# Score and logit products placed between the products of input blocks, and an eighth expert weight tile held ahead

## The edit

Input block 3 is computed in parts between the score steps, and block 7 between the logit steps; blocks 4 to 6 stand between them, and the later blocks move up by one place. The order of the w_ada and w_in tiles, of ScalarE's evacuations and of a part of VectorE's work follows. act, glu, lin and sig become one buffer, which also serves as an eighth tile buffer for the first couple: its tile (pair 3, second expert) is asked for whole once the router's products are done, and the second couple's tiles are asked for by single tiles. Half of the products that gather the second couple's tokens move ahead of the first couple's w2 products.

```diff
-    ada_after = {2: 4, 5: 1, 6: 1, 7: 1, 8: 3, 11: 1, 13: 1, 16: 1, 17: 1, 18: 1, 19: 1}
+    ada_after = {2: 4, 7: 1, 8: 1, 9: 2, 10: 1, 11: 1, 12: 1, 13: 1, 16: 1, 17: 1, 18: 1, 19: 1}
...
-        act = sb("act", [P, KC, 2 * SLOTS], F32, moe)
-        glu = sb("glu", [P, KC, 2 * SLOTS], F32, moe)
-        lin = sb("lin", [P, KC, 2 * SLOTS], F32, moe)
-        sig = sb("sig", [P, KC, 2 * SLOTS], F32, moe)
+        hidden_work = sb("hidden_work", [P, 4, 2 * SLOTS * KC], F32, moe)
+        act, glu, lin, sig = (hidden_work[:, n, :].rearrange("p (k s) -> p k s", k=KC) for n in range(4))
...
+            if s == EXTRA + 1:
+                return hidden_work[:, :, :].rearrange("p a n -> p (a n)")
...
-        RING_TILES = EXPERT_RING + 1
-        HELD = 2 * RING_TILES
+        RING_TILES = EXPERT_RING + 2
+        HELD = RING_TILES + EXPERT_RING
...
+            sp.wait_ge(x2_ready, 8)
+            sp.wait_ge(rt_mm, 2)
+            expert_tile(1, 3, 1)
             sp.wait_ge(first_rows, 1)
-            tile_piece(3, 1, slice(0, 1024))
             tile_piece(4, 0, slice(0, 1024))
+            tile_piece(4, 1, slice(0, 1024))
             sp.wait_ge(first_rows, 2)
-            tile_piece(3, 1, slice(1024, 2048))
             tile_piece(4, 0, slice(1024, 2048))
+            tile_piece(4, 1, slice(1024, 2048))
             sp.wait_ge(tile_used, 1)
-            tile_piece(3, 1, slice(2048, 4096))
             tile_piece(4, 0, slice(2048, 4096))
+            tile_piece(4, 1, slice(2048, 4096))
             sp.wait_ge(first_rows, 3)
-            tile_piece(4, 1, slice(0, 2048))
             tile_piece(5, 0, slice(0, 2048))
+            tile_piece(5, 1, slice(0, 2048))
             sp.wait_ge(tile_used, 2)
-            tile_piece(4, 1, slice(2048, 4096))
             tile_piece(5, 0, slice(2048, 4096))
+            tile_piece(5, 1, slice(2048, 4096))
             sp.wait_ge(tile_used, 3)
-            expert_tile(1, 5, 1)
             expert_tile(2, 0, 0, 1)
+            expert_tile(3, 0, 1, 1)
             sp.wait_ge(tile_used, 4)
-            expert_tile(3, 0, 1, 1)
             expert_tile(2, 1, 0, 1)
-            sp.wait_ge(tile_used, 5)
-            expert_tile(3, 1, 1, 1)
-            with sp.Fori(1, PREV) as i:
-                pair_tiles(i, i * 2, i * 2 + 1, 2)
-                pair_tiles(i + 1, i * 2 + 2, i * 2 + 3, 0, 2)
-            for p, (g, q) in enumerate(END[2:], 2):
+            for used in range(5, 8):
+                sp.wait_ge(tile_used, used)
+                expert_tile(3, used - 4, 1, 1)
+                expert_tile(2, used - 3, 0, 1)
+            sp.wait_ge(tile_used, 8)
+            expert_tile(3, 4, 1, 1)
+            sp.wait_ge(tile_used, 9)
+            expert_tile(2, 5, 0, 1)
+            expert_tile(3, 5, 1, 1)
+            with sp.Fori(2, PREV) as i:
+                pair_tiles(i, i * 2, i * 2 + 1)
+            for p, (g, q) in enumerate(END):
...
-            for n in range(3, 6):
+            for n in range(3, 7):
                 evac_z(n)
+
+            zf = z[:, Z_F:Z_F + 2, :].rearrange("p a n -> p (a n)")
+            zq = z[:, Z_Q:Z_Q + 2, :].rearrange("p a n -> p (a n)")
+            le = level_e[:, :, :].rearrange("p h t -> p (h t)")
+            lx0 = level_x[:, 0, :, :].rearrange("p h t -> p (h t)")
+            lx1 = level_x[:, 1, :, :].rearrange("p h t -> p (h t)")
+            a.wait_ge(z_ready, 7)
+            step(nc.scalar.activation(le, zf, ACT.Abs))
+            step(nc.scalar.activation(le, le, ACT.Exp, scale=-1.0))
+            nc.scalar.activation(le, le, ACT.Ln, bias=1.0).then_inc(hg_exp, 1)
+            evac_z(7)
...
-            evac_z(6)
-            evac_z(7)
+            evac_z(8)
+            evac_z(9)
...
+            a.wait_ge(hg_lin, 1)
+            nc.scalar.activation(lx1, lx1, ACT.Exp, scale=-1.0).then_inc(hg_exp, 1)
+            a.wait_ge(z_ready, 9)
+            nc.scalar.activation(lx0, zq, ACT.Sigmoid).then_inc(hg_exp, 1)
...
-            for tt in range(TT):
-                v.wait_ge(av_mm, tt + 1)
-                after(ob_ready, tt + 1, V.tensor_tensor(
-                    relu[:, tt, :].rearrange("p (h d) -> p h d", h=ATT_H),
-                    ps[:, 4 + tt, :].rearrange("p (h d) -> p h d", h=ATT_H),
-                    small[:, 48 + 8 * tt:56 + 8 * tt].rearrange("p (h o) -> p h o", o=1).broadcast_to([P, ATT_H, ATT_D]), ALU.mult))
...
             step(V.tensor_copy(dec, le))
+            for tt in range(TT):
+                v.wait_ge(av_mm, tt + 1)
+                after(ob_ready, tt + 1, V.tensor_tensor(
+                    relu[:, tt, :].rearrange("p (h d) -> p h d", h=ATT_H),
+                    ps[:, 4 + tt, :].rearrange("p (h d) -> p h d", h=ATT_H),
+                    small[:, 48 + 8 * tt:56 + 8 * tt].rearrange("p (h o) -> p h o", o=1).broadcast_to([P, ATT_H, ATT_D]), ALU.mult))
+
             ada_tile(4, 0)
             ada_tile(4, 1)
...
-            rest = z[:, 6:8, :].rearrange("p a n -> p (a n)")
+            rest = gate_m[:, :]
...
+            def z_open(n):
+                _, full, at = tile_at("in", n)
+                pe.wait_ge(full, at)
+                pe.wait_ge(z_ready, n - 1)
+
+            def z_part(n, lo, hi):
+                w = tile_at("in", n)[0]
+                for m in range(lo, hi):
+                    j, k = m // KC, m % KC
+                    last = mm(ps[:, z_bank(n), T * j:T * j + T], w[:, k, P * j:P * j + P], hT[:, k, :], start=(k == 0), stop=(k == KC - 1))
+                if hi == 2 * KC:
+                    last.then_inc(z_mm, 1)
+
             for n in range(3):
                 z_block(n)
 
+            z_open(3)
+            z_part(3, 0, 4)
             pe.wait_ge(ik_ready, 1)
             pe.wait_ge(z_ready, 2)
             for u in range(8):
...
                               z[lo:lo + 64, Z_IQ + r // 2, T * j + tt * P:T * j + tt * P + P],
                               z[lo:lo + 64, Z_IK, 0:S], start=True, stop=True)
                 last.then_inc(score_mm, 1)
+                z_part(3, 4 + 3 * u // 2, 4 + 3 * (u + 1) // 2)
             ada(2)
-            for n in range(3, 6):
+            for n in range(4, 7):
                 z_block(n)
 
+            z_open(7)
+            z_part(7, 0, 4)
             pe.wait_ge(relu_ready, 8)
             pe.wait_ge(z_ready, 5)
             for u in range(8):
...
                               z[lo:lo + 64, Z_QB + r // 2, T * j + tt * P:T * j + tt * P + P],
                               z[lo:lo + 64, Z_KV, 0:S], start=True, stop=True)
                 last.then_inc(logit_mm, 1)
-            z_block(6)
-            z_block(7)
+                z_part(7, 4 + 3 * u // 2, 4 + 3 * (u + 1) // 2)
+            z_block(8)
+            z_block(9)
 
             pe.wait_ge(logit_ready, 8)
             for u in range(6):
...
                         last = mm(ps[:, 4 + tt, 64 * hd:64 * hd + 64], pT[:, tt + k, hd, :],
                                   z[:, Z_KV, T + 64 * k:T + 64 * k + 64], start=(k == 0), stop=(k == tt))
                 last.then_inc(av_mm, 1)
-            z_block(8)
+            z_block(10)
...
-            z_block(9)
             ada(3)
-            z_block(10)
             z_block(11)
...
-            def gather(n, bank=4):
+            def gather(n, bank=4, first=0, end=KC):
 
                 pe.wait_ge(pick_ready, n * 4 + 4)
-                for k in range(KC):
+                for k in range(first, end):
                     for tt in range(TT):
                         for part in range(3):
                             last = mm(ps[:, bank + k // 4, P * (k % 4):P * (k % 4) + P], h_parts[:, tt, part, d_cols(k)], pick[:, tt, :],
                                       start=(tt == 0 and part == 0), stop=(tt == 1 and part == 2))
-                last.then_inc(gather_mm, 1)
+                if end == KC:
+                    last.then_inc(gather_mm, 1)
 
             def into_tokens(n, bias=False):
 
...
                     pe.wait_ge(list_ready, 1)
                     pe.wait_ge(parts_ready, 2)
                     hidden(g, False)
+                    gather(1, 2, 0, KC // 2)
                     pe.wait_ge(act_ready, 1)
                     down(g, 0)
-                    gather(1, 2)
+                    gather(1, 2, KC // 2, KC)
```

More of the change, by code:

```diff
@@ L207, in build @@
         raw_full = [sem(f"raw_full{s}") for s in range(RING)]
-        expert_full = [sem(f"expert_full{s}") for s in range(EXPERT_RING + 1)]
+        expert_full = [sem(f"expert_full{s}") for s in range(EXPERT_RING + 2)]
         ada_used = sem("ada_used")
@@ L474, in expert_tile, with pair_tiles @@
                 sp.dma_start(expert_slot(s), src.rearrange("p e n -> p (e n)")).then_inc(expert_full[s], 16)
-            def pair_tiles(g, e_a, e_b, first=0, last=TILES):
-                for q in range(first, last):
+            def pair_tiles(g, e_a, e_b):
+                for q in range(TILES):
                     sp.wait_ge(tile_used, g * TILES + (q + 1 - EXPERT_RING // 2))
@@ L746, in _ @@
```

## The computation

```
h = rms_norm(x, norm_mix_w) * (1 + scale_m) + shift_m      # the six shifts, scales and gates: silu(c) @ w_ada + b_ada
z = h @ w_in                                               # 5320 columns, cut into the parts of two mixers and two gates
# sparse attention: score = sum over 8 index heads of iw * relu(iq . ik); the 64 best causal keys of each query;
#   logits = q . k / 8 + relative bias, softmax over the picked keys, times v
# HGRN2: gated linear recurrence with 4 heads, computed in levels of halves
x = x + gate_m * ((sigmoid(gate_a) * (y_a @ w_proj_a) + sigmoid(gate_b) * (y_b @ w_proj_b)) @ w_out)
h = rms_norm(x, norm_ffn_w) * (1 + scale_f) + shift_f
# 32 experts, the best 4 of each token: y = sum of gate * (swiglu(h @ w1[e] + b1[e]) @ w2[e] + b2[e])
x = x + gate_f * y
out = rms_norm(x, final_norm_w)
```

## The kernel as it stood

| | |
|---|---|
| device time, median of 3 runs | 1240.57 us (1238.81 to 1242.39) |
| the profiled execution's own time | 1238.3 us |
| its span | 1236.4 us |
| busy: TensorE / VectorE / ScalarE | 1126.8 / 392.5 / 194.2 us |
| mean granted TensorE clock | 0.969 of full |
| HBM read | 463.93 MB |
| data rate in the experts' steady stretch (600 to 900 us) | 431 GB/s, DMA engines 1.01 busy |
| TensorE's waits for raw_b and raw_ring tiles at L1897 | 55.4 and 24.8 us |
| TensorE's wait for act ahead of the first couple's w2 products (L1919) | 2.0 us |

### One profiled run, no edit

The page is one execution under the profiler, slowest core; times in us unless marked ns, Lnnn a source line. Parts: engine busy times, 40 slices in busy tenths (PEclk is TensorE's granted clock), DMA queues, the critical chain, the costliest instruction groups (busy, mean ns, idle before and its releaser), DMA issues.

```text
span 1236.4 us, 14479 instructions
## 1 busy us (share of the span) xinstructions
PE 1126.8 (91%) x5725; PEld 590.5 (48%) x5725; DVE 392.5 (32%) x830; ACT 194.2 (16%) x417; POOL 14.8 (1%) x27
## 2 busy tenths in 40 slices
PE   6999999999998998989898989898988989898997
PEld 5878899888333343434243433433343434342432
DVE  6486783534613030303030303122130303030424
ACT  3115423003111010102020201011010101010102
POOL 0110000000000000000000000000000000000000
PEclk8889999999999999999999999999999999999999
DMA  9995653785999999999999999999999999999995
GB/s 360 323 309 203 214 171 102 272 328 217 400 377 430 416 431 432 430 430 431 431 431 431 429 431 431 432 430 430 431 431 432 431 430 430 431 431 430 425 419 234
DMA packets 71066, 467.05 MB, mean 378 GB/s; under 512 B 8532, under 2 KB 33416, under 8 KB 45560
## 3 DMA queue, kind: packets, MB, share of 16 engines
q1 hardware_dynamic: 68384, 460.11, 90.2%
q0 software_dynamic: 1616, 6.23, 1.4%
q10 hardware_dynamic: 1032, 0.23, 0.1%
HBM read 463.93 MB, written 2.62 MB: 377 GB/s over the span
## 4 chain that ended last, share of the span: by engine, by line
PE 72%; DMA 25%; DVE 1%; issue 1%; SPq 1%; ACT 1%; DVEq 0%; ACTq 0%
DMA raw_b<-in_w_mlp_dram 23%; PE ps L1897 21%; PE ps L1919 18%; PE ps L1618 8%; PE ps L1877 5%; PE ps L1870 3%; PE ps L1929 3%; PE ps L1763 2%; PE ps L1629 2%; PE ps L1773 2%; DMA raw_ring<-in_w_ada_dram 2%; PE ps L1716 1%; PE ps L1614 1%; PE ps L1553 1%; SPq L474 1%
## 5 line engine op out<-in xcount | busy, mean ns | idle before, releaser
L1897 PE MATMUL ps<-raw_b,xs 128*64 128x512 f32 x1200 | 334.4, 607 | 32.7 <-DMA raw_b<-in_w_mlp_dram 32.7
L1897 PE MATMUL ps<-raw_ring,xs 128*64 128x512 f32 x816 | 263.3, 632 | 48.5 <-DMA raw_ring<-in_w_mlp_dram 24.8
L1919 PE MATMUL ps<-raw_ring,act 128*64 128x512 f32 x720 | 212.5, 595 | 2.0 <-DVE act L1379 2.0
L1897 PEld LDWEIGHTS ps<-raw_b,xs 128*64 128x64 f32 x1200 | 110.3, 140 | 170.6 <-issue 170.6
L1897 PEld LDWEIGHTS ps<-raw_ring,xs 128*64 128x64 f32 x816 | 86.8, 145 | 201.4 <-issue 201.4
L1395 DVE COPY hs_lin<-ps 128x512 f32<-128x512 f32 x16 | 11.1, 691 | 536.2 <-PE ps L1897 536.2
L1919 PEld LDWEIGHTS ps<-raw_ring,act 128*64 128x64 f32 x720 | 64.8, 137 | 134.9 <-issue 132.2
L1919 PE MATMUL ps<-raw_b,act 128*64 128x512 f32 x304 | 120.4, 595 | 0.0
L1618 PE MATMUL ps<-hT,raw_ring 128*128 128x256 f32 x480 | 105.5, 380 | 0.0
L1618 PEld LDWEIGHTS ps<-hT,raw_ring 128*128 128x128 f32 x480 | 90.6, 190 | 12.8 <-issue 0.9
L836 ACT ACTIVATE h<-ps 128x512 f32<-128x512 f32 x16 | 9.6, 597 | 483.6 <-PE ps L1897 483.6
(11 more groups left out here) (315 smaller groups left out, 871.4 us busy)
## 6 DMA issues: line engine op xcount, KB each, us to landing
raw_b<-in_w_mlp_dram SPq DMA_DIRECT2D x89, 2048.0 KB, 18.0
raw_ring<-in_w_mlp_dram SPq DMA_DIRECT2D x87, 2048.0 KB, 15.6
raw_ring<-in_w_ada_dram SPq DMA_DIRECT2D x24, 1024.0 KB, 9.7
raw_ring<-in_w_in_dram SPq DMA_DIRECT2D x20, 1024.0 KB, 7.1
raw_ring<-in_w_mlp_dram SPq DMA_DIRECT2D x15, 1024.0 KB, 10.5
raw_b<-in_w_mlp_dram SPq DMA_DIRECT2D x5, 1024.0 KB, 11.5
raw_b<-in_w_mlp_dram SPq DMA_DIRECT2D x10, 512.0 KB, 14.8
raw_ring<-in_w_out_dram SPq DMA_DIRECT2D x4, 1024.0 KB, 8.3
```

The costliest lines, as they stand in the source:

```text
L1897: last = mm(ps[64 * ab:64 * ab + 64, nb, :], xs[:, 2 * i + j, SLOTS * ab:SLOTS * ab + SLOTS], expert_slot(slot_of(g, i, ab))[:, 2 * FF * j ...
L1919: last = mm(ps[64 * ab:64 * ab + 64, 4 + nb, :], act[:, 4 * i + j, SLOTS * ab:SLOTS * ab + SLOTS], expert_slot(slot_of(g, W1_TILES + i, ab ...
```

## A guess before measuring

TensorE was taken to bound the mixer, the DMA engines at 431 GB/s the experts. 5.6 + 1.5 - 0.5 + 1.0 + 4.4 = 12 us off 1240.6 gave 1228.6 us, range 1223 to 1236.

## On the chip

The edit hardly moved the run time (-0.46%).

The changed kernel takes 1233.96 us as the median of 5 runs (1232.47 to 1235.95), against 1240.57 us before. The ratio is 0.9954, with a 95% interval from 0.9939 to 0.9970, which is 3.7 to 7.6 us off. It is faster, by about half of the 12 us that were forecast: the two medians lie 6.6 us apart, and the ratio says 5.7.

What follows compares the result with a forecast made beforehand.

Steps and rivals of the forecast that it cites:

- the eighth weight tile: Among the experts: a 2 MB tile loaded in a hole of the DMA engines' time, most of its lead kept, 4.4 us saved.
- The step that failed: Score and logit stages of the mixer: with waits filled, scores and logits worth 5.2 us each, saving 5.6 and 1.5 us.
- The clock: Score stage: block 3's products fill TensorE's waits, giving full clock instead of half; part of the 5.6 us saved.
- The 0.5 us taken off for it: Before the levels: VectorE ends the logits about 6 us later, its 5.0 us wait goes; 0.5 us lost.
- The rival of the prediction: Levels: late VectorE stalls TensorE, six full buffers give back the tile's lead; near 1245 us, slower by over 0.3% 0.03.
- The half gather: Ahead of the first w2 products: it fills most of a 2.0 us wait for act, 1 us saved.

## Looking back

### Why the prediction was half right

**The main cause of the gain** is the eighth weight tile. With it (and the second couple's tiles asked for singly, which was not tested without it) and nothing else, the kernel took 1234.87 us against 1241.37, 2.9 to 8.6 us off. The forecast of this term was 4.4 us: a 2 MB tile at 431 GB/s, nearly all kept. The changed kernel moved 23.7 MB between 300 and 360 us where the old one moved 21.3, ran the second couple's w1 products without the wait of 3.5 us that the old one had ahead of the fourth tile pair, and took 4.6 us less from the levels to the end. That the lead would survive the later couples, whose loads run through six buffers, was right: between 600 and 900 us the DMA engines show as busy throughout at 431 GB/s in both kernels.

**The step that failed** is the price of placing the score and logit products between those of the input blocks, which the forecast left at nothing. It took scores and logits to be worth their columns once the waits were filled: 5.2 us each, so 5.6 and 1.5 us saved. The columns were right and the price of changing over was missing. The score and logit products run over 64 rows, the blocks' products over 128, and each change from one to the other cost TensorE 0.2 us (a step of two 128-column products 0.64 in place of 0.45 us, a single block product 0.63 in place of 0.43). At 16 changes a stage that is 3.2 us in each, 6.4 in all. Measured by the chain of waits, scores and the sums of w_ada on TensorE beyond block 3's own 6.9 us went from 12.5 to 10.1 (2.4 saved, not 5.6), and logits beyond block 7's from 6.7 to 8.4 (1.6 lost, not 1.5 saved). The mixer's part alone took 1239.93 us against 1241.00, one microsecond where the forecast had 6.6 for this part. Two runs show the mechanism. With the 64-row products spread over 128 rows by zeros, and the rest left as it was, each stage fell from 15.3 to 12.1 us and the kernel to 1227.49 us, 13.5 below the kernel before, where the forecast was 12. With two steps at a time in place of one, 8 changes in place of 16, it fell to 1226.30.

This is what the Trainium skill says in TensorEngine Tiling (Array Packing), section Key Properties: "Changing tiling mode (not just tile) drains the TensorE". The trace agrees, at 0.2 us for one change at the full clock: the weights of a 64-row step begin to load at 63.13 us, when the block's products ahead of it are just done, and with 128 rows throughout they begin to load 0.4 us before the step's own products do (61.60 and 61.98 us).

The changes of rows account for the whole miss in the logits: with them gone the stage took 12.1 us, block 7's 6.9 and the 5.2 of the forecast. But 5.2 us is not the least that the steps can take, which the forecast did not see either. In the kernel before, neighbouring steps lie in the two halves of the rows and partly ran side by side, as the timeline of TensorE of the kernel before shows for the first two logit steps:

```profile
93.31 0.72 PE L1661 MATMUL ps<-z 64*128 64x128 f32 x8
```

These are four products in 0.72 us, where one step of two took 0.64 once block products stood between the steps. The change gave that overlap away. The same page and section of the Trainium skill says that different tiles "can execute LdWeights and Matmul in parallel"; this row and the kernel with two steps at a time (0.65 us for four products) agree.

**The clock** was forecast rightly. The granted clock was 0.50 (1.2 GHz) from 62 to 70 us before, behind a wait of 1.1 us, and is 1.00 (2.4 GHz) in the changed kernel, where TensorE no longer waits there; the sums of w_ada went from 3.07 to 1.72 us. That and the filled waits are what the score stage gave, 5.6 us before the 3.2 for the changes of rows are taken off.

**VectorE** did no harm, as forecast, but it came much later than the forecast had it. The forecast was that it would end the logits about 6 us later; it ended them at 114.4 in place of 101.1 us, and counted from the end of the third block that is 12 us later, the 6 us and another 6 for the changes of rows in the two stages. The wait of 5.0 us ahead of the levels went, as forecast. VectorE was ready 2.3 us before TensorE came to the first level, and 0.3 us before it came to the second, so nothing was lost and little was left. The 0.5 us taken off for it was not lost. In the kernel with 128 rows throughout VectorE's logits ended 6.0 us later than before, TensorE came to the levels 6.2 us earlier than in the changed kernel, and again it did not wait. The rival of the prediction, a late VectorE that makes the kernel slower, did not happen.

**The half gather** ahead of the first w2 products was put at 1 us. TensorE's wait for act there did fall from 2.0 to 0.7 us, but alone it left the kernel at 1240.84 against 1241.37 us, ratio 1.0002 with an interval of 0.9987 to 1.0017. Alone its lead was gone by the end of the second couple's w1 products: that end came 234.3 us behind the first product of the levels, as before. On top of the tile it was 1.6 us ahead in one profiled execution (229.2 against 230.8 us), which the medians (1234.98 and 1234.87 us) do not bear out; that part stays open.

The sum with the measured terms: 0.8 for scores and logits (2.4 - 1.6), 0.1 from the rest of the mixer, and 4.6 from the levels to the end give 5.5 us, inside the measured 3.7 to 7.6. They are read from one execution of each kernel; the medians differ by 6.6, and the 1.1 us between is not placed.

### What to carry to other kernels

Before small products are put between large ones to fill waits, look at the rows that each of them covers: each change between 64 and 128 rows cost 0.2 us here, and fine interleaving pays for it at every change. Either fill the unused rows with zeros (1227.49 us here) or change over seldom, with steps of opposite row halves next to each other (1226.30). A busy share of 100% does not show this; compare what one product costs inside a run and alone.

Where the DMA engines bound the rest of a kernel, look for holes in their time just before that stretch: a buffer that is dead then can hold one more tile, and what was loaded in the hole stayed won here to the end, in couples where TensorE waited for tiles. Whether it would stay won where free buffers set the pace was not tested.

### What the runs showed of the hardware that was not expected

- A change between float32 products over 64 and over 128 rows costs 0.2 us in either direction at the full clock: a 64-row step of two 128-column products took 0.64 in place of 0.45 us, a single 256-column product behind it 0.63 in place of 0.43. TensorE shows as busy meanwhile (2.00 of 2.00 us at 64 to 66).
- Products in rows 0 to 63 and rows 64 to 127 run side by side: four of 128 columns took 0.65 us and four of 256 columns 1.07, as long as two of them.
- The length of a wait alone does not tell whether the clock falls. Behind waits of 1.1 us (the kernel before) and 1.7 us (two steps at a time) near 60 us the granted clock fell to half; behind one of 0.9 us at the same place (the mixer's part alone) and behind 2.0 us ahead of the first w2 products, near 338 us (the kernel before), it did not. The first row is the wait of the kernel before; the second, of the kernel with two steps at a time, shows such a fall (0.66 in the column of the granted clock):

```profile
61.23 0.90 PE L1644 MATMUL ps<-z 64*128 64x128 f32 x8 [1.06 <-ACT z L686]
```

```profile
60.00:65.00 5.00, 3.60 (x12) 2.73 (x14) 0.57 (x2) 1.61 (x6) 4.99 (x9) 0.66 0.87 276
```
